# Float32 matmuls that walk their columns as two interleaved streams

## The edit

The products of the helper `ring_tile` get an access pattern of three dimensions for the moving operand and for the PSUM destination. With 130 columns the order of the walk is 0, 65, 1, 66, ..., 64, 129, the same for both, so each column still lands in its old place. Weights, counts, types, waits and all other products stay.

```diff
         def grouped(t):
 
             return t.rearrange("p (g i) -> p g i", g=GROUPS)
+
+        def two_streams(t):
+
+            return t.rearrange("p (b a) -> p a b", b=2)
 
...
-                    ins = pe.matmul(p, tile[:, k, :], rhs(k), start=first and k == ks[0], stop=last and k == ks[-1])
+                    ins = pe.matmul(two_streams(p), tile[:, k, :], two_streams(rhs(k)), start=first and k == ks[0], stop=last and k == ks[-1])
                 return ins
```

## What the kernel has to compute

```python
def hybrid_mixer(h, w_in, mix_conv_w, attn_out_g, conv_out_g, w_out):
    proj = h @ w_in                                    # 1024 x 3072
    q, k, v, gate_b, gate_c, u = jnp.split(proj, ...)
    ...
    y = gate_b * causal_dwconv(gate_c * u, mix_conv_w)
    y = group_rmsnorm(y, conv_out_g, N_CONV_GROUPS)
    return jnp.concatenate([attn, y], axis=-1) @ w_out # 1024 x 1024

def conv_glu_ffn(h, ffn_up, ffn_conv_w, ffn_down):
    up = causal_dwconv(h @ ffn_up, ffn_conv_w)         # 1024 x 5632
    gate, val = jnp.split(up, 2, axis=-1)
    return (jax.nn.silu(gate) * val) @ ffn_down        # 2816 x 1024

h = rmsnorm(x, norm1_g);  x = x + hybrid_mixer(h, ...)
h = rmsnorm(x, norm2_g);  x = x + conv_glu_ffn(h, ...)
return rmsnorm(x, final_norm_g)                        # all float32, SEQ = D_MODEL = 1024
```

## The kernel as it stood

| what | value |
|---|---|
| time, median of 3 runs | 266.05 us |
| time of the profiled execution | 265.94 us |
| its span, slowest core | 264.2 us |
| spans of the 8 cores | 263.0 to 264.2 us |
| TensorE (PE) busy | 257.2 us, 97% |
| weight loads (PEld) busy | 236.1 us, 89% |
| VectorE (DVE) busy | 163.5 us, 62% |
| ScalarE (ACT) busy | 104.6 us, 40% |
| mean granted TensorE clock, by core | 0.994 to 0.999 of 2.4 GHz |

### One profiled run, no edit

One profiled execution on the slowest core, in us unless ns is written; L12 is line 12 of the kernel. 1 busy time (PEld: TensorE's weight loads), 2 busy tenths in 40 slices (PEclk: granted clock), 3 DMA queues, 4 the chain that ended last, 5 costly groups with the idle time before them and its releaser, 6 DMA issues.

```text
span 264.2 us, 5183 instructions; the slowest of 8 cores (263.0 to 264.2 us)
## 1 busy us (share of the span) xinstructions
PE 257.2 (97%) x2073; PEld 236.1 (89%) x2073; DVE 163.5 (62%) x412; ACT 104.6 (40%) x220; POOL 6.6 (3%) x24
## 2 busy tenths in 40 slices
PE   8999999999999999999999999999999999999991
PEld 8888888789879999898999999999999999999981
DVE  2587981192798433346033299987777777777763
ACT  4758870400275522334143433442242242242262
POOL 2000000150000000000000000000000000000000
PEclk9999999999999999999999999999999999999999
DMA  7999995394999999995028995999999999542002
GB/s 190 258 310 311 321 335 202 83 264 148 259 274 343 331 316 311 339 338 213 4 82 228 305 343 124 194 319 323 327 336 324 342 305 332 187 143 97 1 2 79
DMA packets 17016, 63.03 MB, mean 239 GB/s; under 512 B 1888, under 2 KB 2400, under 8 KB 16352
## 3 DMA queue, kind: packets, MB, share of 16 engines
q1 hardware_dynamic: 16704, 62.24, 74.9%
q10 hardware_dynamic: 288, 0.46, 0.5%
HBM read 62.16 MB, written 0.52 MB: 237 GB/s over the span
## 4 chain that ended last, share of the span: by engine, by line
PE 95%; DVE 2%; ACT 1%; issue 1%; POOL 0%; ACTq 0%; POOLq 0%
PE score L994 29%; PE bank L994 16%; PE score L1097 4%; PE bank L1097 4%; PE bank L901 4%; PE bank L900 4%; PE bank L899 4%; PE bank L906 2%; PE score L935 2%; PE bank L940 2%; PE bank L936 2%; PE bank L935 2%; PE score L936 2%; PE score L940 2%; PE score L899 2%; PE score L901 2%
## 5 line engine op out<-in xcount | busy, mean ns | idle before, releaser
L994 PEld LDWEIGHTS score<-h_norm,w_late 128*128 128x128 f32 x272 | 31.9, 190 | 0.6
L994 PE MATMUL score<-h_norm,w_late 128*128 128x130 f32 x272 | 32.4, 274 | 0.0
L550 ACT ACTIVATE act_z<-z_g 128x128 f32<-128x128 f32 x22 | 6.9, 311 | 49.4 <-DVE z_g L736 49.4
L672 DVE TENSOR_TENSOR wd_lo<-wd_raw,wd_hi 128x1024 fp32r<-128x1024 f32 x21 | 25.6, 1219 | 0.0
L510 ACT ACTIVATE wd_hi<-wd_raw 128x1024 fp32r<-128x1024 f32 x22 | 23.0, 1045 | 0.0
L899 PE MATMUL bank<-wd_hi,a_hi 128*128 128x512 f32 x44 | 18.8, 427 | 0.0
L994 PE MATMUL bank<-h_norm,w_late 128*128 128x130 f32 x144 | 17.4, 274 | 0.0
L901 PE MATMUL bank<-wd_hi,a_lo 128*128 128x512 f32 x44 | 17.3, 394 | 0.0
L900 PE MATMUL bank<-wd_lo,a_hi 128*128 128x512 f32 x44 | 17.3, 393 | 0.0
L994 PEld LDWEIGHTS bank<-h_norm,w_late 128*128 128x128 f32 x144 | 17.0, 190 | 0.3
L1097 PE MATMUL score<-far_T,x_far 64*128 64x256 f32 (+1 forms) x96 | 15.4, 382 | 0.0
(11 more groups left out here) (254 smaller groups left out, 551.6 us busy)
## 6 DMA issues: line engine op xcount, KB each, us to landing
w_late<-in_wb SPq DMA_DIRECT2D x31, 512.0 KB, 16.9
wd_raw<-in_wd SPq DMA_DIRECT2D x22, 512.0 KB, 12.1
w_first<-in_wb SPq DMA_DIRECT2D x19, 512.0 KB, 15.9
w_late<-in_wa SPq DMA_DIRECT2D x8, 512.0 KB, 14.4
x_raw<-in_xt SPq DMA_DIRECT2D x7, 512.0 KB, 8.2
w_first<-in_wa SPq DMA_DIRECT2D x7, 512.0 KB, 12.7
x_far<-in_xk SPq DMA_DIRECT2D x2, 1536.0 KB, 19.7
wv_raw<-in_wv SPq DMA_DIRECT2D x2, 1024.0 KB, 11.2
```

The source lines that it names most:

```text
L672: dve.tensor_tensor(wd_lo[:, n], wd_raw[:, n], wd_hi[:, n].bitcast(F32), ALU.subtract).then_inc(wd_made, 1)
L994: ins = pe.matmul(p, tile[:, k, :], rhs(k), start=first and k == ks[0], stop=last and k == ks[-1])
```

## A guess before measuring

The prediction took TensorE to bound the kernel from end to end; with the jumps hidden at 0 us as the likeliest case, it forecast 266.3 us, with a range of 262.0 to 290.0 us.

## On the chip

Run time went up by 10.7%.

The changed kernel takes 294.4 us (median of three runs); against the kernel before the ratio is 1.107, 95% interval 1.103 to 1.110, so it is slower by 10.7%, or 28.4 us of 266 us. Single runs of both kernels were longer, at a lower granted clock on some cores (311.33 us for the changed one, with which its median is 294.55 us), and are left out of every ratio here. The range given was 262.0 to 290.0 us.

What follows compares the result with a forecast made beforehand.

Steps and rivals of the forecast that it cites:

- What bounds the kernel: Whole kernel: TensorE bound from end to end, chain of waits nearly all matmuls; the changed line has some 119 us of it.
- The price of a product before: Changed line's float32 products: 130 columns take 223.8 ns, 537 cycles at 2.4 GHz, 4.13 a column, in two records.
- nothing else moves: Rest of the kernel: products, columns, weight loads and waits stay, no other line is touched, next to no waiting absorbs a loss.
- hidden if a jump costs no more than the spare cycle a column: Changed products: each column's 65-word jump in SBUF and PSUM fits the float32 record's second cycle; likeliest case, 0 us.
- The PSUM side: Changed products' PSUM write: its 65-word jumps were priced together with those of the SBUF read, likeliest 0 us.
- The other side, "one cycle more per column and record", 325 us: Changed products: jumps exceed the spare cycle, adding 59 us, all on the chain; chance 0.30 for slower by over 2%.
- The gain that was held possible: Changed line's 544 products: the 17 cycles over, 7.1 ns each, might be won, 3.9 us or 1.5%; no row supported it.

## Looking back

### Why the prediction was wrong

- **The main cause.** The kernel lost 10.7% because the moving operand was read as two streams 65 words apart. With the read side alone interleaved the kernel took 294.41 us (ratio 1.106), with the write side alone 266.0 us (0.999), against 266.1 us before and 294.4 us with both. Each float32 product leaves two matmul records. In an unbroken run a record of 130 columns rose from 111.9 to 140.8 ns; 960 of them make 27.7 us, and 128 records of 132 columns, at 7.5 ns each, 1.0 us more. It is the distance that makes it dear: with the second stream 63 words behind instead, read side alone, the kernel took 272.7 us, and with 64 words 297.1 us.
- **What bounds the kernel: right.** The prediction had TensorE as the bound from end to end. It was busy for 97% of the span, and 98% after. All of the loss went through to the end: the records explain 28.7 us and the kernel lost 28.4 us.
- **The price of a product before: right.** A product took 4.13 cycles a column: 2 in each of its two records, and 17 cycles over for the whole product. The count of 544 products and the claim that nothing else moves also held: TensorE's busy time grew by 28.0 us, and those of VectorE and ScalarE moved by 0.5 us each.
- **The step that failed: "hidden if a jump costs no more than the spare cycle a column".** A column takes one cycle in the wide split products and two in a record of these, and the prediction took the second cycle as spare time for the jump. So it set the loss to 0 as the likeliest case, with no row of any walk that jumps to show it, and it priced all jumps alike. The runs show that the price depends on when the read begins a new 16 bytes. One stream whose every column lies in another 16 bytes (every 4th column read) took 228 ns a record of 128 columns, 4.3 cycles a column; with a new 16 bytes at every second column (every 2nd column read) it took 115.3 ns, and in order 111.6 ns. So about one line of 16 bytes in 4.3 cycles is the pace, and two columns of 2 cycles each nearly cover it. On average two streams keep that pace with ease, as each of their lines serves 4 columns. But 65 words apart, both streams begin a line in adjacent columns, and the times fit a wait there that isn't made up. Moved to 63 words, with as many jumps, the whole kernel took 272.7 us; at 64 words 297.1 us. So the spare cycle did hide the jumps nearly (4 to 8 ns a record), and not the line starts side by side (22 to 23 ns more).
- **A difference that was in hand.** The change gives tiles of 130 columns a distance of 65 words and tiles of 132 columns one of 66. The prediction treated them as one. The trace after has them at 140.6 and 120.0 ns.
- **The PSUM side: right in the outcome.** The prediction took the jumps of the read and of the PSUM write as one term, at 0 us. For the write that held: with the write side alone interleaved, the records stayed at 7.16 us for 64. The Trainium skill, Advanced Engine Details and Errata, section PSUM Cachelines, says that an access pattern that is not contiguous slows matmuls down significantly. The measurement differs and decides for these float32 products at 2 cycles a column, where the kernel took 266.0 us against 266.1 us; no run here shows a faster type.
- **The read side in lines.** The same page of the Trainium skill, section SBUF Cachelines, gives lines of 16 bytes and says that at least two hits on a line are needed to absorb the latency of the memory. For one stream the traces agree: a record of 128 columns took 115.3 ns with two columns a line and 228 ns with one. The same section of the Trainium skill says that a different line at each access brings a penalty. With two streams each access goes to another line than the last, so by that sentence every distance would be dear; the traces have 116 ns at 66 words and 138 ns at 65, so it agrees at 65 and hardly at 66.
- **The other side, "one cycle more per column and record", 325 us.** This was the prediction's way to a loss: each jump a cycle dearer than the spare one. The direction was right, the size twice too large (59 us for 28.4 us), and the price does not hang on the jump as such: 28.9 ns a record of 130 columns is 69 cycles, 0.53 a column.
- **The gain that was held possible, 3.9 us from the 17 cycles over in a product: none came.** No walk took a record under that of the walk in order; the best were 112 ns (pairs 67 apart, fours 64 apart) against 111.6 to 111.9.
- **What stays open.** That lines are kept at hand, and that a late line is what stalls, is inferred from the times of the walks; no record shows a fetch. Two or three lines at hand fit all of them; three streams, which would tell the two apart, weren't tried. Why one stream that reads every 16th column (218 ns) is cheaper than one that reads every 8th (233 ns) is not explained.

### What to carry to other kernels

Before giving a float32 moving operand a walk out of order, write down in which column each stream enters a new 16 bytes: on average at least two columns a line, no two line starts in adjacent columns, and no more than two streams (four lost, three weren't tried). A distance of 2 or 3 modulo 4 words between two streams kept the loss to 4 to 8 ns a record of 128 to 132 columns, one of 0 or 1 cost 26 to 29 ns. If columns must be reordered, do it on the PSUM side of a float32 product, which was free here for two streams 64 to 68 words apart. When one changed line covers two shapes, work out the access pattern of each before pricing it.

### What the hardware showed that was not expected

- One word in the distance of two streams, 63 or 64, is worth 24 us in this kernel, while of the distances tried only the remainder modulo 4 words mattered (a record of 128 columns took 138 ns at 64 and at 128 words, and 116 ns at 66 and at 130).
- The write into PSUM took no more time with jumps of 64, 65, 66 and 68 words (1.78 to 1.79 us for 16 records of 128 columns, as in order).
- Four streams lose nearly everything that two keep: 221 to 223 ns a record of 128 columns at each distance, next to 228 ns for a walk in which no column shares 16 bytes with the one before.
